# Weights that arrive in halves of a unit, each half waited for and given back by itself

## The chip, the cores and the metric

The kernel runs on one core of a Trainium2 chip. The metric is the device time of one execution in microseconds; lower is better. A core has TensorE (PE in the profile; its weight loads are PEld), VectorE (DVE), ScalarE (ACT), GpSimd (POOL) and SyncE (SP), which here does nothing but issue weight transfers, and 16 DMA engines that move the bytes.

## The reference, cut to what matters

Two layers of a diffusion backbone over 256 tokens of width 1024, in f32. The first layer has attention with Fourier channels and a dense SwiGLU; the second has a gated short convolution and a mixture of eight experts, of which each token goes to two:

```python
def swiglu(h, w_gate, w_up, w_down):
    return (jax.nn.silu(h @ w_gate) * (h @ w_up)) @ w_down

for e in range(N_EXPERTS):                        # 8 experts, D_EXPERT = 3584
    out = out + combine[..., e:e + 1] * swiglu(h, w_gate[e], w_up[e], w_down[e])
```

Every sub-layer is wrapped in normalisations with shift, scale and gate. The work is small beside the weights: the experts alone have 8 x 3 x 1024 x 3584 f32 numbers, 352 MB.

## The kernel before, in words

All large weights stand in DRAM in the order in which they are used, as `stream`: 222 units of 128 partitions x 4096 f32 (`UNIT`), 2 MB each. In SBUF there is `ring`, seven slots of one unit (`RING = 7`); unit n goes to slot n mod 7. SP issues one transfer for a unit. The first seven go out at once; for each later one SP waits until `used[slot]` says that the slot's former unit has been used up. A transfer that lands adds 16 to `landed[slot]`; who reads the unit waits for that. The first 54 units (`BASE`) serve the stages before the experts: modulation, attention, SwiGLU, convolution. Their readers wait with `wait_landed` and give slots back with `used_up`.

Each expert has 21 units (`PER_EXPERT`), three laps of the ring: 14 for gate and up (`gate_up`), then seven for down (`down`). TensorE alone reads them. An expert computes only the tokens that chose it, gathered into `hTe`, padded to one of the widths 64, 96, 128, 144, 160, 192 or 256; TensorE's program has one arm of code for each width and jumps from expert to expert. In the profiled execution the eight experts have the widths 64, 96, 144, 64, 128, 64, 96 and 64, in this order. The data are the same in every run.

Up to width 96 a gate/up unit is done with the tokens as the stationary operand (L1357, reduction index k outermost, two column tiles of 64 for each k, so 16 products at width 64); after every unit its predecessor's result is transposed (L1327). From width 128 on the weights are stationary (L1339, 32 products, output block b outermost, then gate or up, then k). The down units are at L1392: four blocks f of the expert's hidden width in a unit. A product shows as two records of PE. A unit is waited for ahead of its first product by `landed_of`, whose value depends on the expert's number in a register. It is given back late: a gate/up unit by the first product of the next unit (`done_before`), at widths with a 32-token block two units at a time; a down unit by its own last product; the last down unit of an expert by the first product of `combine` (L1420), behind the transposes of the next expert's tokens (L1274).

Within a unit the expert's weights lie so that the first 2048 numbers of each partition are k = 0 to 3 (gate and up) or f = 0 and 1 (down).

Of the kernel before, what the change touches and what calls it, by code (L numbers as in the profile page):

```python
# [21 lines left out]
P = 128  # L22
D = 1024
KD = D // P
# [17 lines left out]
RING = 7  # L42
UNIT = 4096
# [42 lines left out]
BASE = len(ORDER)  # L86
GU_UNITS = NFE // 2
PER_EXPERT = GU_UNITS + NFE // 4
UNITS = BASE + E * PER_EXPERT
assert PER_EXPERT % RING == 0 and len(WIDTHS) <= 8  # L90
LAPS = PER_EXPERT // RING


V_C, V_B0, V_G, V_CONV, V_ROUTER, V_END = 0, 16, 32, 64, 88, 152
# [6 lines left out]
def build(nc, stream, x_in, ctx_in, vecs, consts, rope, dft, gains, ada_b, norm_w, late, out):  # L101
    ctx = ExitStack()
    with ctx:
# [3 lines left out]
        def sem(name):  # L107
            return ctx.enter_context(nc.semaphore(name))

        ring = sb("ring", [P, RING, UNIT])  # L110
# [67 lines left out]
        logit, tmp8, first, second, chosen = (small(16 * i, 8, 8) for i in range(5))  # L178
        slot_of = small(80, 8, 8)

        landed = [sem(f"landed{s}") for s in range(RING)]
        used = [sem(f"used{s}") for s in range(RING)]
        small_in, x_in_s, ctx_in_s, tables_in = sem("small_in"), sem("x_in"), sem("ctx_in"), sem("tables_in")
        rows_in, bias_in, late_in = sem("rows_in"), sem("bias_in"), sem("late_in")
        acc_zero, tables_ok, psum_zero, eps_ok = sem("acc_zero"), sem("tables_ok"), sem("psum_zero"), sem("eps_ok")
# [28 lines left out]

        def wait_landed(eng, what):
            n = AT[what]
            eng.wait_ge(landed[n % RING], 16 * (n // RING + 1))

        def used_up(ins, what):
            ins.then_inc(used[AT[what] % RING], 1)  # L220
# [27 lines left out]
        @block.sync  # L248
        def _(sp):
            sp.dma_start(vec[:, :], vecs).then_inc(small_in, 16)  # L250
            sp.dma_start(cst[:, :], consts).then_inc(small_in, 16)
            sp.dma_start(x[:, :, :], x_in.rearrange("(b p) d -> p b d", p=P)).then_inc(x_in_s, 16)
            for s in range(RING):
                if s == AT["mod", 1]:
                    sp.dma_start(ctx_x, ctx_in.rearrange("(b p) d -> p b d", p=P)).then_inc(ctx_in_s, 16)
                sp.dma_start(ring[:, s, :], stream[s, :, :]).then_inc(landed[s], 16)
            with sp.Fori(1, UNITS // RING) as lap:
                for s in range(RING):
                    sp.wait_ge(used[s], lap)
                    sp.dma_start(ring[:, s, :], stream[lap * RING + s, :, :]).then_inc(landed[s], 16)  # L260
            for s in range(UNITS % RING):
                sp.wait_ge(used[s], UNITS // RING)
                sp.dma_start(ring[:, s, :], stream[UNITS - UNITS % RING + s, :, :]).then_inc(landed[s], 16)


        @block.gpsimd
# [625 lines left out]
        def _(pe):  # L892
# [124 lines left out]
            for n in range(TB * NQ + 5):  # L1017
# [21 lines left out]
                if m >= 0 and m % 2:  # L1039
                    i, b = m // 4, (m // 2) % 2  # L1040
# [234 lines left out]
                                                xn[:, b, (2 * j + i) * P:(2 * j + i + 1) * P], ident)  # L1275
                    last.then_inc(gather_ps, 1)

            def landed_of(e, i):
                n = BASE + i
                pe.wait_ge(landed[n % RING], e * (16 * LAPS) + 16 * (n // RING + 1))  # L1280
                return n % RING

            pe.wait_ge(sel_ok, 1)
            gather()
# [22 lines left out]
            def wide_steps(width):  # L1307

                return [(b, g, k) for b in range(2) for g in range(2) for k in range(KD)] if is_wide(width) else []
# [21 lines left out]
            def gate_up(e, width):  # L1331
                for u in range(GU_UNITS):
                    landed_of(e, u)
                    if u >= 2:
                        pe.wait_ge(e_a, e * GU_UNITS + u - 1)
                    done, count = done_before(width, u), 0
                    for b, g, k in wide_steps(width):
                        w = ring[:, (BASE + u) % RING, k * 512 + g * 256 + b * P:k * 512 + g * 256 + (b + 1) * P]
                        last = pe.matmul(ps[:, 2 * (u % 2) + b, g * SEQ:g * SEQ + width], w, hTe[:, k, 0:width],  # L1339
                                         start=(k == 0), stop=(k == KD - 1))  # L1340
                        if count < len(done):
                            last.then_inc(used[(BASE + done[count]) % RING], 1)
                        count += 1
                    for b, (s0, n) in enumerate([] if is_wide(width) else BLOCKS[width]):
                        tiles = P // n
                        if tiles == 4 and u % 2 == 0:
                            continue
                        bank = 2 * (u % 2) + b
                        for k in range(KD):
                            for r in range(tiles):  # L1350
                                v = u if tiles < 4 else u - 1 + r // 2
                                w = ring[:, (BASE + v) % RING, k * 512:(k + 1) * 512]
                                to = ps[n * r:n * (r + 1), bank, :]
                                if tiles > 1:
                                    w = w.rearrange("p (g c n) -> p g c n", g=2, c=2)[:, :, r % 2, :]
                                    to = to.rearrange("p (g c n) -> p g c n", g=2, c=2)[:, :, 0, :]
                                last = pe.matmul(to, hTe[:, k, s0:s0 + n], w, start=(k == 0), stop=(k == KD - 1))  # L1357
                                if count < len(done):
                                    last.then_inc(used[(BASE + done[count]) % RING], 1)
                                count += 1  # L1360
                    last.then_inc(e_ps, 1)
                    if u == 1:
                        pe.wait_ge(comb_ok, e * 4 + 4)
                    if u and not is_wide(width):
                        turn(e, width, u - 1)

            def down(e, width):
                done, count = done_before(width, GU_UNITS), 0
                blocks = list(enumerate(BLOCKS[width]))
                final = NFE // 4 - 1  # L1370
                for d in range(NFE // 4):
                    s = landed_of(e, GU_UNITS + d)
                    pe.wait_ge(e_a if is_wide(width) else eT_ok, e * GU_UNITS + 2 * d + 2)
                    w = ring[:, s, :].rearrange("p (f n) -> p f n", f=4)
                    if d == final and len(blocks) * 2 - (blocks[-1][1][1] < P) < 4:
                        pe.sem_inc(ye_ps, 4 - len(blocks) * 2 + (blocks[-1][1][1] < P))  # L1376
                    for b, (s0, n) in (blocks[::-1] if d == final else blocks):
                        tiles = P // n
                        if d == 0 and b == 1 and not is_wide(width):
                            pe.wait_ge(eT_ok, (e + 1) * GU_UNITS)  # L1380
                        for h in ((1, 0) if d == final else (0, 1)) if tiles == 1 else (0,):
                            bank = 2 * b + h
                            for f in range(4):
                                j = 4 * d + f
                                u = j // 2 if tiles < 4 else 2 * d + 1
                                c = n * (f % 2 if tiles < 4 else f)
                                a_T = aT_e[:, u, b, c:c + n]
                                if is_wide(width):
                                    a_T = aT_e[:, j // 2, j % 2, s0:s0 + n]
                                for half in (h,) if tiles == 1 else (0, 1):  # L1390
                                    r = half * (tiles // 2) + f % (tiles // 2) if tiles > 1 else 0
                                    last = pe.matmul(ps[n * r:n * (r + 1), 4 + bank, :], a_T,  # L1392
                                                     w[:, f, half * BANK:(half + 1) * BANK],
                                                     start=(j < max(1, tiles // 2)), stop=(j >= NFE - max(1, tiles // 2)))
                                    if count < len(done):
                                        last.then_inc(used[(BASE + done[count]) % RING], 1)
                                    count += 1
                            if d == final:
                                last.then_inc(ye_ps, 2 if (b, width) == (1, 96) else 1)
                        if d < final and b == len(blocks) - 1:  # L1400
                            last.then_inc(used[s], 1)
                        if d == 0 and b == 0 and not is_wide(width):
                            turn(e, width, GU_UNITS - 1)
                    if d == TURN_AFTER:
                        with pe.If(e < E - 1):
                            turn_expert(e)
                if is_wide(width):
                    pe.sem_inc(eT_ps, GU_UNITS)
# [136 lines left out]
```

## Time and profile before

| what | value |
|---|---|
| three runs | 1504.7 us median, 1501.15 to 1507.27 |
| profiled execution | 1503.32 us, span 1501.5 us |
| TensorE busy | 1438.5 us, 96% of the span |
| TensorE weight loads busy | 925.9 us, 62% |
| VectorE, ScalarE, GpSimd busy | 374.8, 249.2, 42.0 us |
| moved by DMA | 476.94 MB, mean 318 GB/s |
| weight transfers | 222 of 2048 KB, median 13.3 us from issue to landing |

The span runs from the first to the last instruction that the profile shows; the time of the execution is 1.8 us longer. "Busy" of TensorE counts overlapping products once. The time to landing includes the time that a transfer stands behind others in its queue.

### The profile page before, as it was taken

How to read it: one execution, taken by the hardware profiler on the slowest of the kernel's cores; microseconds unless marked ns; L12 is line 12 of the kernel's file. 1: busy time of each engine (PE TensorE's matmuls, PEld its weight loads, DVE VectorE, ACT ScalarE, POOL GpSimd, SP SyncE). 2: the span in 40 equal slices, each digit the busy share in tenths (PEclk: the TensorE clock that was granted, in tenths of full speed). 3: DMA queues.
4: the chain of work that ended last, by engine and by line, in shares of the span. 5: the costliest groups of instructions: out<-in, count | busy, mean ns of one | idle time of the engine just before them, and what ended most of it. 6: DMA issues, size and time to landing. Idle time of an engine off the chain costs nothing.

```text
span 1501.5 us, 21814 instructions
## 1 busy us (share of the span) xinstructions
PE 1438.5 (96%) x9384; PEld 925.9 (62%) x9384; DVE 374.8 (25%) x644; ACT 249.2 (17%) x487; POOL 42.0 (3%) x54
## 2 busy tenths in 40 slices
PE   6999999999999979999999999998999999999996
PEld 3456698874588556355369973554996463553452
DVE  3667533420156432021010100211110111210222
ACT  3145210000110022121010000221000121220221
POOL 1000010000000012000000000000000000000000
PEclk9999999999999979999999999999999999999999
DMA  9861676860769529999977776799988799999995
GB/s 379 369 253 74 227 308 247 320 237 4 280 230 353 206 113 404 425 426 427 427 321 262 262 267 230 316 428 424 418 299 309 285 416 429 424 426 428 387 427 241
DMA packets 37101, 476.94 MB, mean 318 GB/s; under 512 B 5923, under 2 KB 6259, under 8 KB 8592
## 3 DMA queue, kind: packets, MB, share of 16 engines
q1 hardware_dynamic: 32800, 467.90, 77.6%
q0 software_dynamic: 3920, 6.53, 1.3%
q8 instruction: 85, 1.39, 0.4%
q10 hardware_dynamic: 288, 1.05, 0.2%
q14 instruction: 8, 0.07, 0.0%
HBM read 478.66 MB, written 2.12 MB: 320 GB/s over the span
## 4 chain that ended last, share of the span: by engine, by line
PE 85%; DMA 9%; DVE 4%; issue 1%; ACT 1%; SPq 0%; DVEq 0%; ACTq 0%
PE ps L1357 23%; PE ps L1339 14%; PE ps L1392 14%; PE ps L1140 10%; DMA ring<-stream 8%; PE ps L1113 8%; PE ps L1191 5%; DVE acc L593 2%; PE ps L1420 2%; PE ps L1327 1%; PE ps L937 1%; PE ps L1035 1%; PE ps L1274 1%; PE ps L997 1%; PE ps L1051 1%
## 5 line engine op out<-in xcount | busy, mean ns | idle before, releaser
L1357 PE MATMUL ps<-ring,hTe 128*64 128x256 f32 (+1 forms) x3584 | 357.6, 382 | 3.0 <-issue 1.7
L1392 PE MATMUL ps<-ring,aT 128*64 128x512 f32 (+2 forms) x1232 | 286.7, 597 | 10.8 <-DMA ring<-stream 9.4
L1357 PEld LDWEIGHTS ps<-ring,hTe 128*64 128x64 f32 (+1 forms) x3584 | 214.2, 130 | 124.0 <-issue 14.6
L1339 PE MATMUL ps<-hTe,ring 128*128 128x144 f32 (+1 forms) x1792 | 213.4, 283 | 7.5 <-issue 7.5
L1339 PEld LDWEIGHTS ps<-hTe,ring 128*128 128x128 f32 x1792 | 213.0, 193 | 9.2 <-issue 9.2
L1392 PEld LDWEIGHTS ps<-ring,aT 128*64 128x64 f32 (+2 forms) x1232 | 97.2, 139 | 190.1 <-issue 177.3
L867 DVE TENSOR_TENSOR aT<-hT,ps 128x512 f32<-128x512 f32 x112 | 77.0, 688 | 507.6 <-ACT hT L499 507.6
L1140 PE MATMUL ps<-hT,ring 128*128 128x256 f32 (+1 forms) x832 | 153.4, 347 | 0.0
L499 ACT ACTIVATE hT<-ps 128x512 f32<-128x512 f32 x112 | 66.9, 597 | 508.3 <-PE ps L1357 301.1
L1140 PEld LDWEIGHTS ps<-hT,ring 128*128 128x128 f32 x832 | 138.1, 191 | 15.7 <-issue 1.0
L1113 PE MATMUL ps<-ring,aT 128*128 128x512 f32 x240 | 104.5, 594 | 0.0
L593 DVE SCALAR_TENSOR_TENSOR acc<-ring,silu_c,acc 128x1024 f32<-128x1024 f32 x80 | 102.7, 1284 | 3.5 <-DMA ring<-stream 0.8
L1191 PE MATMUL ps<-hT,ring 128*128 128x256 f32 (+1 forms) x480 | 83.9, 337 | 0.0
L1191 PEld LDWEIGHTS ps<-hT,ring 128*128 128x128 f32 x480 | 76.2, 191 | 7.9 <-issue 0.5
L1113 PEld LDWEIGHTS ps<-ring,aT 128*128 128x128 f32 x240 | 45.1, 190 | 56.2 <-issue 56.2
L873 DVE COPY acc<-ps 128x512 f32<-128x512 f32 x16 | 10.7, 689 | 257.6 <-PEq L1376 234.9
L513 ACT ACTIVATE acc<-ps 128x512 f32<-128x512 f32 x16 | 9.6, 597 | 265.5 <-PE ps L1392 155.2
L492 ACT ACTIVATE aT<-ps 128x512 f32<-128x512 f32 x84 | 49.9, 594 | 18.2 <-PE ps L1327 18.2
L937 PE MATMUL ps<-ring,hT 128*128 128x512 f32 x96 | 45.5, 632 | 1.1 <-DVE hT L569 1.1
L937 PEld LDWEIGHTS ps<-ring,hT 128*128 128x128 f32 x96 | 19.2, 202 | 25.0 <-issue 23.5
L1327 PEld LDWEIGHTS ps<-cst,aT 128*128 128x128 f32 x98 | 12.5, 139 | 35.2 <-issue 35.2
L332 POOL DMA_INDIRECT xn<-rows_store,token_at x14 | 14.1, 1004 | 700.9 <-PE ps L1274 542.1
(186 smaller groups left out, 688.2 us busy)
## 6 DMA issues: line engine op xcount, KB each, us to landing
ring<-stream SPq DMA_DIRECT2D x222, 2048.0 KB, 13.3
gg<-norm_w POOLq DMA_DIRECT2D x4, 512.0 KB, 11.9
x<-x_in SPq DMA_DIRECT2D x1, 1024.0 KB, 5.8
hTe<-ctx_in SPq DMA_DIRECT2D x1, 1024.0 KB, 22.9
rows_store<-xn POOLq DMA_DIRECT2D x1, 1024.0 KB, 4.4
out<-x ACTq DMA_DIRECT2D x2, 512.0 KB, 2.7
aT<-dft POOLq DMA_DIRECT2D x1, 512.0 KB, 10.6
aT<-rope POOLq DMA_DIRECT2D x1, 256.0 KB, 6.8
```

The costliest lines, as they stand in the source:

```text
L492: act.activation(aT_e[:, u, :, :].rearrange("p b n -> p (b n)"), ps[:, 6 + u % 2, :], ACT.Copy).then_inc(eT_ok, 1)
L499: act.activation(gated_e[:, u % 2, :, :], ps[:, q:q + 2, 0:SEQ], ACT.Silu).then_inc(e_silu, 1)
L593: last = dve.scalar_tensor_tensor(out=dst, in0=slot(what)[:, k * D:(k + 1) * D][:, cols], scalar=silu_c[:, 4 * h + k, 0:1], in1=dst, op0=A ...
L867: dve.tensor_tensor(aT_e[:, u, :, :], gated_e[:, u % 2, :, :], ps[:, q:q + 2, SEQ:2 * SEQ], ALU.mult).then_inc(e_a, 1)
L937: last = pe.matmul(ps[:, blk, :], lhs[:, k, b * P:(b + 1) * P], w[:, k, :], start=(k == 0), stop=(k == KD - 1))
L1113: last = pe.matmul(ps[:, 4 + 2 * b + h, :], lhs(k)[:, b * P:(b + 1) * P], w[:, k % per_unit, h * BANK:(h + 1) * BANK], start=(k == 0), sto ...
L1140: last = pe.matmul(ps[:, j % 4, g * SEQ + t0:g * SEQ + t1], w[:, j % 2, g, k, :], hT[:, k, t0:t1], start=(k == 0), stop=(k == KD - 1))
L1191: last = pe.matmul(ps[:, bank, c + t0:c + t1], w[:, i % 4, k, :], hT[:, k, t0:t1], start=(k == 0), stop=(k == KD - 1))
L1339: last = pe.matmul(ps[:, 2 * (u % 2) + b, g * SEQ:g * SEQ + width], w, hTe[:, k, 0:width], start=(k == 0), stop=(k == KD - 1))
L1357: last = pe.matmul(to, hTe[:, k, s0:s0 + n], w, start=(k == 0), stop=(k == KD - 1))
L1392: last = pe.matmul(ps[n * r:n * (r + 1), 4 + bank, :], a_T, w[:, f, half * BANK:(half + 1) * BANK], start=(j < max(1, tiles // 2)), stop=( ...
L1420: last = pe.matmul(ps[:, 4 + i, :], selT[rows, b, t * P:(t + 1) * P], y_slot[rows, b, y0:y0 + BANK], start=(b == 0), stop=(b == len(blocks ...
```

## The change

A unit is moved by two transfers of 1 MB, columns 0 to 2047 and 2048 to 4095 of every partition, each with a `landed` semaphore of its own. The stages before the experts wait for both halves and give a unit back whole. In the experts TensorE waits for the first half ahead of a unit, and for the second ahead of the first product that reads it (k = 4, or f = 2). The product that is the first past the first half's last use adds to a new semaphore, `first_used[slot]`; SP issues the next first half on that, and the second half on `used[slot]`, in this order in its one queue.

```diff
+HALF = UNIT // 2
+def base_units(s):
+    return (BASE - s + RING - 1) // RING
...
-        landed = [sem(f"landed{s}") for s in range(RING)]
+        landed = [[sem(f"landed{s}_{h}") for h in range(2)] for s in range(RING)]
         used = [sem(f"used{s}") for s in range(RING)]
+        first_used = [sem(f"first_used{s}") for s in range(RING)]
...
         def wait_landed(eng, what):
             n = AT[what]
-            eng.wait_ge(landed[n % RING], 16 * (n // RING + 1))
+            for h in range(2):
+                eng.wait_ge(landed[n % RING][h], 16 * (n // RING + 1))
...
+            def load(n, s, h):
+                sp.dma_start(ring[:, s, h * HALF:(h + 1) * HALF],
+                             stream[n, :, h * HALF:(h + 1) * HALF]).then_inc(landed[s][h], 16)
...
-            with sp.Fori(1, UNITS // RING) as lap:
+            with sp.Fori(1, BASE // RING + 1) as lap:
                 for s in range(RING):
                     sp.wait_ge(used[s], lap)
-                    sp.dma_start(ring[:, s, :], stream[lap * RING + s, :, :]).then_inc(landed[s], 16)
+                    for h in range(2):
+                        load(lap * RING + s, s, h)
...
+            with sp.Fori(BASE // RING + 2, UNITS // RING) as lap:
+                for s in range(RING):
+                    sp.wait_ge(first_used[s], lap - base_units(s))
+                    load(lap * RING + s, s, 0)
+                    sp.wait_ge(used[s], lap)
+                    load(lap * RING + s, s, 1)
...
-            def landed_of(e, i):
+            def landed_of(e, i, h=0):
                 n = BASE + i
-                pe.wait_ge(landed[n % RING], e * (16 * LAPS) + 16 * (n // RING + 1))
+                pe.wait_ge(landed[n % RING][h], e * (16 * LAPS) + 16 * (n // RING + 1))
                 return n % RING
+            def half_done(ins, i):
+                ins.then_inc(first_used[(BASE + i) % RING], 1)
...
                     for b, g, k in wide_steps(width):
+                        if (b, g, k) == (0, 0, KD // 2):
+                            landed_of(e, u, 1)
...
+                        elif (b, g, k) == (1, 1, KD // 2):
+                            half_done(last, u)
...
                         for k in range(KD):
+                            if b == 0 and k == KD // 2:
+                                landed_of(e, u, 1)
...
+                                elif k == KD // 2 and r < len(finished):
+                                    half_done(last, finished[r])
...
                             for f in range(4):
+                                if f == 2 and (b, h) == first_pass:
+                                    landed_of(e, GU_UNITS + d, 1)
...
+                                    elif f == 2 and (b, h) == last_pass and half == h:
+                                        half_done(last, GU_UNITS + d)
```

## Rows read from the trace of the kernel before

**Rows 1.** The page: chain that ended last by engine; costliest groups, L1392.

```profile
PE 85%; DMA 9%; DVE 4%; issue 1%; ACT 1%; SPq 0%; DVEq 0%; ACTq 0%
...
L1392 PE MATMUL ps<-ring,aT 128*64 128x512 f32 (+2 forms) x1232 | 286.7, 597 | 10.8 <-DMA ring<-stream 9.4
```

**Rows 2.** The chain in time, first expert: start us, us, what.

```profile
612.46 1.02 PE ps L1392 x3
...
613.63 23.41 DMA ring<-stream
637.04 0.14 issue
637.18 3.65 PE ps L1392 x16
```

**Rows 3.** The timeline of PE, first expert: start, us, line, count, idle before.

```profile
616.23 10.52 PE L1392 MATMUL ps<-ring,aT 128*64 128x512 f32 x48
627.30 3.65 PE L1392 MATMUL ps<-ring,aT 128*64 128x512 f32 x16 [0.55 <-DMA ring<-stream]
632.19 3.65 PE L1392 MATMUL ps<-ring,aT 128*64 128x512 f32 x16 [1.24 <-DMA ring<-stream]
```

**Rows 4.** The chain in time, fourth, sixth and eighth expert.

```profile
1006.45 1.02 PE ps L1392 x3
...
1029.64 3.65 PE ps L1392 x16
...
1250.12 1.02 PE ps L1392 x3
...
1274.55 3.65 PE ps L1392 x16
...
1461.53 1.02 PE ps L1392 x3
...
1484.60 3.67 PE ps L1392 x16
```

**Rows 5.** The timeline at the first expert's start, all engines.

```profile
558.71 7.13 PE L1357 MATMUL ps<-ring,hTe 128*64 128x256 f32 x64 [1.28 <-DVE hTe L817]
...
562.98 11.93 SPq L260 DMA_DIRECT2D ring<-stream  x4
```

**Rows 6.** Windows: length, busy (records) of five engines, clock, DMA share, GB/s.

```profile
556.00:563.00 7.00, 5.72 (x47) 3.96 (x47) 1.74 (x4) 0.91 (x2) 2.15 (x6) 1.00 0.02 3
...
605.00:637.00 32.00, 29.06 (x163) 11.10 (x159) 2.06 (x3) 3.38 (x7) 0.00 (x0) 1.00 1.01 428
...
1400.00:1407.00 7.00, 6.08 (x36) 3.19 (x32) 3.63 (x7) 3.79 (x6) 0.00 (x0) 1.00 0.96 386
1407.00:1414.00 7.00, 6.21 (x58) 4.34 (x60) 1.44 (x3) 0.60 (x1) 0.00 (x0) 1.00 0.75 274
```

**Rows 7.** DMA queues in 605:637, 1499:1501.5 and 4:5.9: packets, MB, share of 16.

```profile
q1 hardware_dynamic: 945, 13.68, 100.5%
...
q10 hardware_dynamic: 144, 0.52, 51.7%
...
q1 hardware_dynamic: 182, 0.75, 101.0%
```

**Rows 8.** The chain in time from the execution's start.

```profile
1.67 5.85 DMA x<-x_in
...
20.35 34.45 DMA ring<-stream
```

**Rows 9.** The chain in time at the jumps to other widths' code.

```profile
768.70 3.39 issue
772.09 111.49 PE ps L1339 x896
...
1037.11 4.15 issue
...
1406.08 1.71 issue
```

**Rows 10.** Instructions that write the ring: SP's issues, ns min/median/max.

```profile
L260 SPq DMA_DIRECT2D ring<-stream x210: 332/333/1384, 20.4 to 1443.0; - x105
```

More of the change, by code:

```diff
@@ L255, in _ @@
                     sp.dma_start(ctx_x, ctx_in.rearrange("(b p) d -> p b d", p=P)).then_inc(ctx_in_s, 16)
-                sp.dma_start(ring[:, s, :], stream[s, :, :]).then_inc(landed[s], 16)
-            with sp.Fori(1, UNITS // RING) as lap:
+                for h in range(2):
+                    load(s, s, h)
+            with sp.Fori(1, BASE // RING + 1) as lap:
                 for s in range(RING):
                     sp.wait_ge(used[s], lap)
-                    sp.dma_start(ring[:, s, :], stream[lap * RING + s, :, :]).then_inc(landed[s], 16)
+                    for h in range(2):
+                        load(lap * RING + s, s, h)
+            lap = BASE // RING + 1
+            for s in range(RING):
+                if (lap - 1) * RING + s < BASE:
+                    sp.wait_ge(used[s], lap)
+                else:
+                    sp.wait_ge(first_used[s], 1)
+                load(lap * RING + s, s, 0)
+                sp.wait_ge(used[s], lap)
+                load(lap * RING + s, s, 1)
+            with sp.Fori(BASE // RING + 2, UNITS // RING) as lap:
+                for s in range(RING):
+                    sp.wait_ge(first_used[s], lap - base_units(s))
+                    load(lap * RING + s, s, 0)
+                    sp.wait_ge(used[s], lap)
+                    load(lap * RING + s, s, 1)
+            lap = UNITS // RING
             for s in range(UNITS % RING):
-                sp.wait_ge(used[s], UNITS // RING)
-                sp.dma_start(ring[:, s, :], stream[UNITS - UNITS % RING + s, :, :]).then_inc(landed[s], 16)
+                sp.wait_ge(first_used[s], lap - base_units(s))
+                load(lap * RING + s, s, 0)
+                sp.wait_ge(used[s], lap)
+                load(lap * RING + s, s, 1)
         @block.gpsimd
@@ L1348, in gate_up @@
                         bank = 2 * (u % 2) + b
+                        finished = ([] if b < len(BLOCKS[width]) - 1 else [u - 1, u] if tiles == 4 else [u])
                         for k in range(KD):
+                            if b == 0 and k == KD // 2:
+                                landed_of(e, u, 1)
                             for r in range(tiles):
@@ L1376, in down @@
                         pe.sem_inc(ye_ps, 4 - len(blocks) * 2 + (blocks[-1][1][1] < P))
+                    passes = [(b, h) for b, (s0, n) in (blocks[::-1] if d == final else blocks)
+                              for h in (((1, 0) if d == final else (0, 1)) if n == P else (0,))]
+                    first_pass, last_pass = passes[0], passes[-1]
                     for b, (s0, n) in (blocks[::-1] if d == final else blocks):
```

## The prediction

> **What bounds the kernel now.** I read the shares of the chain that ended last first, to see whose time counts. TensorE has 85% of it and weight transfers 9%, and the page's costliest lines put almost all of TensorE's waits for weights at one place, L1392, 9.4 us [rows 1]. So the kernel is bound by TensorE, except where the chain runs through a transfer. Following the chain in time, there are four such stretches among the experts and one at the start. The four lie in the second part of the experts of width 64 (the first, fourth, sixth and eighth). In the first, TensorE leaves the chain at 613.6 and comes back 23.4 us later, when the last of the 21 units has landed [rows 2]. The windows say why: the 16 DMA engines are full there, 1.01 of their time at 428 GB/s, so a unit of 2.097 MB takes 4.90 us [rows 6], while TensorE does a gate/up unit in 7.13 / 2 = 3.57 us [rows 5] and a down unit in about 3.44. An expert of width 64 begins with a full ring, eats the lead of seven units, and has none left for the last few.
>
> How much is lost: in the first expert three down units run in 10.52 us, the last of them taking 3.65, so they start (10.52 - 3.65) / 2 = 3.44 us apart. The seventh would start 5 x 3.44 = 17.2 us after the second, at 633.4; it starts at 637.18, 3.77 us late [rows 2, 3]. From the first down unit on the chain that is 20.95 us without a wait. The same count in the three others gives 1027.40 against 1029.64, 1271.07 against 1274.55, 1482.48 against 1484.60: 2.24, 3.48 and 2.12 us [rows 4]. In all 11.6 us: no more than that can be won from waits for weights among the experts.
>
> **The release half a unit earlier.** When such an expert starts, the ring is full and the DMA engines stand still (0.02 busy before 563) [rows 6]. Now the first transfer goes out at 562.98, after the first product of the second unit [rows 5]. With the change the first half goes out after the ninth of the first unit's 16 products, half a unit or 1.78 us earlier; the second half follows at the old moment, and 1 MB takes 2.45 us, so the stream is not broken between them. All later transfers of that expert come 1.78 us earlier.
>
> **The wait for a half.** The last unit lands at 637.04 and 3.65 us of work follow it [rows 2]. With the change only its second half, 1.83 us, must follow the last landing. That gives back 3.65 - 1.83 = 1.82 us.
>
> **The price: more and shorter packets.** Each partition row of a transfer shrinks from 16 KB to 8 KB, so each of 16 engines moves 16 pieces for a unit in place of 8, and there is one more completion. The trace has no 8 KB rows. Queue 1 in 605 to 637 spends 1.005 x 32 x 16 = 515 engine-us on 13.68 MB, 0.616 us per 16 KB. Two queues move 4 KB rows: the stores of the output, 0.517 x 2.5 x 16 = 20.7 engine-us for 32 times 16 KB, 0.646 us; and the load of x in its first microseconds, 1.010 x 1.9 x 16 = 30.7 for 182 / 4, 0.675 us [rows 7]. Three more packets cost 0.030 to 0.059 us, one 0.010 to 0.020; eight more in a unit 0.08 to 0.16 us. Call this d. Below nothing it can't be, since no byte is saved; zero is the other end. I take 0.08: the stores ran alone from their start to their end, the load of x shared its first microseconds with the start of everything else.
>
> **The sum.** Where the DMA engines set the end, a width-64 expert gains 1.82 + 1.78 - 14 d, since 14 units follow the first release.
> - First expert: 3.60 - 1.12 = 2.48 us, under its 3.77.
> - Fourth: 2.48, but only 2.24 were lost; 2.24.
> - Sixth to eighth are one stream. The engines were idle for 0.04 x 7 + 0.25 x 7 = 2.0 us around 1407, where the ring was full again [rows 6]; slower transfers and an earlier TensorE use that up. So 3.60 + 2.0 - 56 x 0.08 = 1.12 us (limit 3.48 + 2.12).
> - Start: the chain runs 34.45 us through transfers [rows 8], eight units deep, and these stages wait for both halves and give back whole units: a loss of 8 x 0.08 = 0.64 us.
>
> Together 2.48 + 2.24 + 1.12 - 0.64 = 5.2 us. The profiled execution took 1503.3 (span 1501.5 and 1.8 around it), 1.4 under the median of the runs shown. 1503.3 - 5.2 = **1498.1 us**.
>
> **What I cost at nothing.** Each expert gets 21 more waits on TensorE, against a register's value, 168 in all. One such wait already stands at every unit's start: the 896 records of 14 units of width 144 run through in one piece [rows 9], and three down units, with waits between, leave no gap [rows 3]. TensorE's sequencer has them done while earlier products still run. Without that cover each would cost up to the 0.14 us between a landing and the start of the product that waited for it [rows 2], 23.5 us in all. I take zero. SP issues 222 more transfers at 0.33 us [rows 10], 0.7 us for a unit against 4.90; behind SP's new wait for a first half stands the wait for the same slot's second half, which comes later anyway, and nobody else uses that queue. In the experts of width 96, 128 and 144 TensorE is slower than the transfers, and halves that arrive earlier only wait. The stages before the experts use units whole; transfers there are off the chain after 54.8. TensorE stands 3.39, 4.15 and 1.71 us at a jump into another width's code [rows 9]; the added instructions move that code, and those stalls may vanish or grow. I take no change, and up to 4 us either way for the range.
>
> **Rivals.**
> - *The packets cost next to nothing* (d up to 0.03). For: a 16 KB row moves at 26.6 GB/s per engine and the 4 KB stores at 25.4, so the loss with 8 KB may be lost in the noise. Against: both rows of 4 KB are slower. At d = 0 the gains are 3.60 + 2.24 + 5.6 = 11.4 us: 1491.9. At 0.03: 3.18 + 2.24 + 3.92 - 0.24 = 9.1: 1494.2.
> - *The stream gets slower by more than it starts earlier*: the other side. The place is the same packets. With the fourth expert under its limit the sum is 12.8 - 92 d: nothing is left at d = 0.14, and from d = 0.22 (4.5% of a unit) on the kernel is slower by over 7.5 us. At the full loss that 4 KB rows show, 0.059 us per 16 KB or 0.47 per unit, it is 12.8 - 43 = -30 us: 1534. For it: the row of x, half way to that point. A 1 MB transfer by itself took 5.85 us [rows 8], far over 2.45. Against: the row of the stores, at half of x's loss.
> - *Each transfer's fixed part shows.* A 1 MB transfer by itself took 5.85 us from issue to landing [rows 8] and takes 2.45 in a full stream, so 3.40 us are fixed. If the added transfer of every unit paid them, d would be 3.40 and the sum 12.8 - 313 = -300 us: 1803. Against: the last units of the first expert start 4.89 us apart [rows 3], which is no more than their bytes take, so with work queued behind it a transfer pays nothing fixed. The Trainium skill states this rule (DMA: Bandwidth & Descriptors, Anatomy of one DMA, with 2.0 us as the fixed part). By that figure one 2 MB unit would take 6.8 us, an estimate from the page, and the trace of a queue that is never empty doesn't agree.
> - *The waits on TensorE are not hidden.* 168 x 0.14 = 23.5 us lost, 5.2 won: 1521.6. Against: the rows above. For: the products of width 64 follow one another four times as densely as the down products, so the sequencer has less room there; half of it would be 1510.
> - *The change does nothing that counts*: the halves come earlier but queue behind the same bytes, the last unit's wait being set by the stream. Then only 1.82 us in each of four experts minus 92 d remains, 0 within 1 us: 1503.
>
> **How the numbers follow.** Forecast (d from 0.04 to 0.14, gains of 0 to 8 us) 0.50; packets nearly free 0.28; slower stream 0.08; the fixed part 0.02; waits showing 0.04; nothing 0.08. About 0.5% or 7.5 us is what timing can tell from no change. Faster by more takes the cheap packets and a little of the forecast with luck in the code's place: 0.32. Slower by more: slower stream, fixed part and waits, less their mild ends: 0.12. The rest, 0.56, is the same. The likeliest case itself spans 1495 to 1503. The range goes down to the free packets with some luck, 1490, and up to a d of about 0.18, 1508: outside are the far ends of the slower stream and the waits, and the fixed part.
>
> **What would show it.** The four chains through a transfer end with half a down unit, and the waits at L1392 fall from 9.4 us to under 4. In each width-64 expert the first transfer goes out 1.8 us sooner after the first product. The DMA windows at full load show 421 GB/s where they show 428; 412 or less would mean that d is over 0.18 and the sum wrong. Gaps between the records of L1339 or L1357 inside a unit would show the waits. If the three stalls at code jumps differ by several us, that is code, not halves.

## The result, and the profile after

Seventeen executions of each kernel gave a median of 1501.79 us against 1505.98 before. The ratio is 0.9981, with a 95% interval of 0.9972 to 0.9989: 2.9 us won, between 1.7 and 4.2. (The two medians lie 4.2 us apart; the text goes by the ratio and its interval.) The forecast was 5.2. The sign held and the waits fell as foreseen, but the start and the jumps into other code gave back about half of it, and the jumps are no term of the forecast's sum.

The profiled execution after has a span of 1500.1 us, 1.4 under before. The page of the changed kernel, its chain by engine and the group that answers to L1392 (now L1441), beside [rows 1]:

```profile
PE 87%; DMA 5%; DVE 4%; SPq 2%; issue 1%; ACT 1%; DVEq 0%
...
L1441 PE MATMUL ps<-ring,aT 128*64 128x512 f32 (+2 forms) x1232 | 285.6, 596 | 3.0 <-DMA ring<-stream 1.7
```

TensorE's waits for weights at the down units went from 9.4 to 1.7 us (2.3 in a second profile of the changed kernel). The chain of the first expert, which answers to [rows 2] (start us, us, what):

```profile
614.42 1.02 PE ps L1441 x3
...
615.59 22.82 DMA ring<-stream
638.41 0.04 issue
638.45 1.94 PE ps L1441 x8
```

It still runs through a transfer, but half a down unit follows the landing, 8 records in 1.94 us where 16 took 3.65. Next the chain in time at the experts' starts and jumps, of the kernel before; rows that [rows 9] show are left out:

```profile
952.78 7.06 PE ps L1357 x64
...
1196.45 7.06 PE ps L1357 x64
...
1407.79 7.13 PE ps L1357 x64
...
1488.27 0.02 issue
```

and of the changed kernel:

```profile
560.67 7.13 PE ps L1399 x64
...
768.26 3.31 issue
...
951.64 7.13 PE ps L1399 x64
...
1033.97 3.92 issue
...
1193.84 1.38 issue
1195.22 7.13 PE ps L1399 x64
...
1402.61 2.96 issue
1405.58 10.06 PE ps L1399 x64
...
1466.10 20.77 PE ps L1441 x96
```

Cut at these rows, the 1.4 us of the two profiled executions are made up so (us; "won" is before minus after):

| piece | before | after | won |
|---|---|---|---|
| up to the first expert's first product | 558.71 | 560.67 | -1.96 |
| first expert, to the end of its last down unit | 82.12 | 79.72 | 2.40 |
| from there to the first stall at a jump | 127.87 | 127.87 | 0 |
| third expert with its jump | 184.08 | 182.53 | 1.55 |
| stall at the fourth expert | 0 | 0.85 | -0.85 |
| fourth | 84.33 | 82.33 | 2.00 |
| fifth with its jump | 159.34 | 159.87 | -0.53 |
| stall at the sixth | 0 | 1.38 | -1.38 |
| sixth and seventh | 209.63 | 207.39 | 2.24 |
| stall at the eighth | 1.71 | 2.97 | -1.26 |
| eighth, to the end of its last down unit | 80.48 | 81.29 | -0.81 |
| rest | 13.23 | 13.23 | 0 |

The waits that the change attacks gave 2.40 + 2.00 + 2.24 us, and 2.1 more in the eighth expert, which does not wait in this execution: its last six down units run through in 20.77 us, where the last began 2.12 us late [rows 4]. That is 8.7 of the 11.6 us that could be won. The 2.1 are owed in part to the eighth expert's slow first records, told below, which gave the transfers time: in the changed kernel's second profile these records lose 1.68 us in place of 2.93, and a last half unit follows a landing again. The 1.55 us won at the third expert are no merit of the change: 1.47 of them are its 896 records, 111.49 us before and 110.02 after, for which TensorE was granted 0.61 of its clock in the first 3.9 us before and 1.00 after.

What took most of it back stands at three places. The start is late by 2 us where 0.64 were allowed. Three jumps into the code of width 64 stall longer. And the eighth expert's first 64 records need 10.06 us for 7.13: after its stall TensorE ran at half clock. The windows of the changed kernel show that, at full load and at the eighth expert's start (columns as in [rows 6]):

```profile
605.00:637.00 32.00, 31.53 (x184) 12.83 (x182) 3.04 (x5) 4.46 (x8) 0.00 (x0) 1.00 1.02 422
...
1405.00:1412.00 7.00, 6.42 (x32) 3.75 (x34) 0.00 (x0) 0.00 (x0) 0.00 (x0) 0.53 0.91 357
```

The first of the two also gives the price: 422 GB/s for 428, so 4.97 us for a unit of 4.90, d = 0.07.

Two theories for the jumps. **Theory C, contention**: the code comes through the same DMA engines as the weights, and with slots given back early weights move at the moment of the jump. **Theory L, length**: TensorE's code grew by 168 waits and loads later wherever the weights are. Two for the start. **Theory S, share**: GpSimd's loads at the start run beside the weights, and with smaller pieces on the weights' side they take a larger share. **Theory P, price**: the packets cost more there, or SP's queue is full.

### The profile page after: what moved, and what is told of

Read it like the earlier page. It is cut to its first block, busy times and chain, and to the rows that moved or that the text cites. A ratio compares the mean times of both kernels' runs of the same rounds, so it can differ in the third digit from the quotient of the medians.

```text
span 1500.1 us, 22480 instructions
## 1 busy us (share of the span) xinstructions
PE 1439.2 (96%) x9384; PEld 926.3 (62%) x9384; DVE 374.8 (25%) x644; ACT 249.3 (17%) x487; POOL 42.1 (3%) x54
## 3 DMA queue, kind: packets, MB, share of 16 engines
HBM read 478.66 MB, written 2.12 MB: 320 GB/s over the span
## 4 chain that ended last, share of the span: by engine, by line
PE 87%; DMA 5%; DVE 4%; SPq 2%; issue 1%; ACT 1%; DVEq 0%
PE ps L1399 24%; PE ps L1441 16%; PE ps L1376 14%; PE ps L1172 10%; PE ps L1145 8%; PE ps L1223 5%; DMA ring<-stream 5%; DVE acc L625 2%; PE ps L1471 2%; PE ps L1362 2%; SPq L262 1%; PE ps L969 1%; PE ps L1067 1%; PE ps L1306 1%; PE ps L1029 1%
## 5 line engine op out<-in xcount | busy, mean ns | idle before, releaser
L1441 PE MATMUL ps<-ring,aT 128*64 128x512 f32 (+2 forms) x1232 | 285.6, 596 | 3.0 <-DMA ring<-stream 1.7
L1441 PEld LDWEIGHTS ps<-ring,aT 128*64 128x64 f32 (+2 forms) x1232 | 97.0, 139 | 181.3 <-issue 173.3
```

What stands on the lines that cost most here:

```text
L1441: last = pe.matmul(ps[n * r:n * (r + 1), 4 + bank, :], a_T, w[:, f, half * BANK:(half + 1) * BANK], start=(j < max(1, tiles // 2)), stop=( ...
```

## The experiments

Ratios are to the kernel before, with 95% intervals. 0.1% is 1.5 us.

**The code alone.** Whole transfers and returns as before, TensorE's code as changed:

```diff
-                sp.dma_start(ring[:, s, h * HALF:(h + 1) * HALF],
-                             stream[n, :, h * HALF:(h + 1) * HALF]).then_inc(landed[s][h], 16)
+                if h == 0:
+                    sp.dma_start(ring[:, s, :], stream[n, :, :]).then_inc(landed[s][0], 16)
...
-                    sp.wait_ge(first_used[s], lap - base_units(s))
-                    load(lap * RING + s, s, 0)
...
-                pe.wait_ge(landed[n % RING][h], e * (16 * LAPS) + 16 * (n // RING + 1))
+                pe.wait_ge(landed[n % RING][0], e * (16 * LAPS) + 16 * (n // RING + 1))
```

> Transfers and returns are those of before (whole units, one semaphore); TensorE's code is that of the change, with 168 more waits (on what has already landed) and the counts of returned halves, which nobody waits for. Theory C (at a jump the code of the next width comes through the same DMA engines as the weights, so the stalls grew because weights now move at that moment): TensorE stands as before at the jumps to the fourth, sixth and eighth expert, 0, 0 and 1.7 us; time as before, ratio 0.999 to 1.001. Theory L (the longer code loads later, wherever the weights are): stalls of 0.9, 1.4 and 3.0 us as in the changed kernel and the half clock at the eighth, 6 us in all, ratio 1.004. Rival W (the waits themselves cost): gaps inside units and up to 23 us, ratio up to 1.015.

Measured: 1505.76 us, ratio 1.0011 (0.9998 to 1.0023). Its chain, at the sixth and the eighth expert:

```profile
1189.90 3.44 PE ps L1455 x8
1193.33 7.06 PE ps L1383 x64
...
1402.94 2.00 issue
1404.94 7.13 PE ps L1383 x64
```

No stall stands between the combining products (x8) and the sixth expert's first unit, the stall at the eighth is 2.0 us, and the clock is whole. Theory L falls, whose ratio of 1.004 lies outside the interval, and with it rival W, that the added waits themselves cost: 168 waits cost at most 0.2%, and the interval includes no cost at all.

**The price alone.** Halves, but both waited for ahead of a unit and the unit given back whole:

```diff
-            with sp.Fori(1, BASE // RING + 1) as lap:
+            with sp.Fori(1, UNITS // RING) as lap:
                 for s in range(RING):
                     sp.wait_ge(used[s], lap)
                     for h in range(2):
                         load(lap * RING + s, s, h)
...
-                    sp.wait_ge(first_used[s], lap - base_units(s))
-                    load(lap * RING + s, s, 0)
...
                     landed_of(e, u)
+                    landed_of(e, u, 1)
```

> Transfers are halved, but TensorE waits for both halves ahead of every unit and gives units back whole: the price alone. With 0.07 us a unit: start 1.9 us later as in the changed kernel, waits at the down units 1.0 us longer in the first and in the fourth expert, 56 x 0.07 - 2.0 = 1.9 us longer over the sixth to eighth; 5.8 us in all, ratio 1.004. Theory C: no stall at the jumps to the fourth and sixth expert, since slots come back as late as before; at the eighth the stream is behind and busy, so 3 us there and perhaps the half clock, ratio up to 1.007. Theory L: the stalls of the changed kernel, 0.9, 1.4 and 3.0 us.

Measured: 1515.32 us, ratio 1.0070 (1.0054 to 1.0087), 10.5 us slower: the upper end of what was expected. At the sixth expert there is no stall, at the eighth one of 3.14 us, and its first unit pair runs at reduced clock:

```profile
1414.64 3.14 issue
1417.78 8.81 PE ps L1380 x64
```

So the change buys its gains at a price of 0.7%, more than three times what stays. The longer stall at the eighth expert comes with the halves alone, without early returns. The page has TensorE's idle time ahead of the down units, 14.8 us where [rows 1] have 10.8:

```profile
L1421 PE MATMUL ps<-ring,aT 128*64 128x512 f32 (+2 forms) x1232 | 287.4, 597 | 14.8 <-issue 13.4
```

**The wait alone.** As the price alone, with the second half's wait where the change has it:

```diff
                     landed_of(e, u)
-                    landed_of(e, u, 1)
...
+                            if b == 0 and k == KD // 2:
+                                landed_of(e, u, 1)
```

> Halves, with the wait for the second half ahead of the first product that reads it, but units given back whole. Against the price alone (1.007) it gains half a down unit, 1.8 us, at the end of each stretch that the transfers bound: first, fourth, and sixth to eighth expert; 5.5 us, ratio 1.0035. Theory C: no stall at the jumps to the fourth and sixth expert. If the waiting for halves were worth nothing: 1.007.

Measured: ratio 1.0004 (0.9990 to 1.0018). Against the price alone that is 9.9 us, more than the 5.5 expected. The idle time ahead of the down units accounts for 6.0, 8.8 us for 14.8:

```profile
L1425 PE MATMUL ps<-ring,aT 128*64 128x512 f32 (+2 forms) x1232 | 288.1, 597 | 8.8 <-DMA ring<-stream 7.3
```

In the profiles another 1.7 us is the first expert's first 64 records, at full clock here (7.13 us) and at reduced clock there (8.82); nothing in the edit reaches these records. The rest stays open. There is no stall at the fourth and the sixth expert.

**The early return alone.** The changed kernel, with both waits ahead of a unit (the down units alike):

```diff
                     landed_of(e, u)
+                    landed_of(e, u, 1)
...
-                            if b == 0 and k == KD // 2:
-                                landed_of(e, u, 1)
```

> Halves, given back early, but TensorE waits for both ahead of a unit. Against the price alone (1.007) the stream of a width-64 expert starts 1.8 us earlier, in the first, the fourth and the sixth: 5.3 us won; theory C takes 0.9 and 1.4 of them back at the jumps to the fourth and sixth expert: ratio 1.005. Without theory C's stalls 1.0035.

Measured: ratio 1.0024 (1.0011 to 1.0036), 6.9 us better than the price alone, where theory C had allowed some 3: its ratio of 1.005 lies outside the interval, and the time by itself fits the 1.0035 expected without these stalls. In the chain the stall at the sixth expert is there all the same (0.91 us), the one at the fourth isn't. The idle time ahead of the down units is 9.5 us:

```profile
L1437 PE MATMUL ps<-ring,aT 128*64 128x512 f32 (+2 forms) x1232 | 286.5, 596 | 9.5 <-issue 8.0
```

So both parts work. In idle time they give 6.0 and 5.3 us apart, and 11.8 together (14.8 to the changed kernel's 3.0): they add up. By the ratios it is 16.8 us apart and 13.4 together, a difference that the intervals taken together don't show.

**The last slot held.** The changed kernel, but the slot of an expert's last down unit takes both halves at the whole unit's return (the seventh and fourteenth unit of an expert use that slot too, and are held with it):

```diff
+LAST_SLOT = (BASE + PER_EXPERT - 1) % RING
...
                 for s in range(RING):
-                    sp.wait_ge(first_used[s], lap - base_units(s))
+                    if s != LAST_SLOT:
+                        sp.wait_ge(first_used[s], lap - base_units(s))
+                    else:
+                        sp.wait_ge(used[s], lap)
                     load(lap * RING + s, s, 0)
```

> As the changed kernel, but the slot that holds an expert's last down unit takes both halves only when the whole unit is given back, so that no weights are set off early just ahead of a jump. Theory C: the stalls at the jumps to the fourth and sixth expert (0.86 and 1.38 us) go to nearly 0, that at the eighth stays (its engines are busy anyway); 2 us below the changed kernel, ratio to before 0.997. Theory L: TensorE's code is the same, so the three stalls stay as they are.

Measured: 1500.31 us, ratio 0.9971 (0.9962 to 0.9981). The ratio alone doesn't separate it from the changed kernel; the chain does. Neither the fourth nor the sixth expert starts with a stall, that at the eighth is 3.14. The windows over the combining products ahead of the sixth expert, where the jump's code has to arrive, in the kernel before:

```profile
1193.01:1196.45 3.44, 3.44 (x11) 1.25 (x11) 3.19 (x7) 1.99 (x3) 1.98 (x2) 1.00 0.51 107
```

in the changed kernel:

```profile
1190.40:1193.84 3.44, 3.44 (x9) 1.18 (x7) 3.19 (x7) 2.00 (x3) 1.98 (x2) 1.00 0.91 310
```

and with the last slot held:

```profile
1192.11:1195.54 3.43, 3.43 (x10) 1.24 (x11) 3.17 (x7) 2.00 (x3) 1.98 (x2) 1.00 0.46 110
```

The DMA engines are 0.51 busy and TensorE goes on without a stall; 0.91 busy and it stands 1.38 us; 0.46 and it goes on. The code-only kernel reads 0.52 and no stall. Code does come this way: the changed kernel's queues between 1189 and 1197 have a row of their own for it (q8). The kernel before has one too in that window, of one packet.

```profile
q1 hardware_dynamic: 285, 2.06, 76.2%
q0 software_dynamic: 239, 0.28, 9.7%
q8 instruction: 2, 0.03, 1.4%
```

**A whole start.** The 54 units ahead of the experts move whole, the rest as changed:

```diff
+            def load_whole(n, s):
+                sp.dma_start(ring[:, s, :], stream[n, :, :]).then_inc(landed[s][0], 16)
...
-                for h in range(2):
-                    load(s, s, h)
+                load_whole(s, s)
...
-            for h in range(2):
-                eng.wait_ge(landed[n % RING][h], 16 * (n // RING + 1))
+            eng.wait_ge(landed[n % RING][0], 16 * (n // RING + 1))
```

> The 54 units of the stages ahead of the experts move whole, with one wait each; the experts are as in the changed kernel. If the later start of the experts (560.7 for 558.7) comes from the halves there, by any mechanism, it is gone: experts start at 558.7 and the time is 1.9 us below the changed kernel, ratio to before 0.997. If it comes from elsewhere, the start stays at 560.7. GpSimd's loads of norm_w should need 20 us again in place of 14.

Measured: 1498.91 us, ratio 0.9962 (0.9948 to 0.9975). Experts start at 558.47, and norm_w's loads land in 20.3 us again. The DMA issues in 20 to 60 us, changed kernel:

```profile
gg<-norm_w POOLq DMA_DIRECT2D x2, 512.0 KB, 13.7
```

and with the whole start:

```profile
gg<-norm_w POOLq DMA_DIRECT2D x2, 512.0 KB, 20.3
```

**norm_w later.** GpSimd issues these two loads (first used at 142 us) only after the ninth unit has landed; once on the changed kernel, once on the kernel before:

```diff
+            wait_landed(pool, ("ada0", 0, 1))
             for i in range(2):
                 pool.dma_start(gg[:, i, :], ...)
```

> The changed kernel, but GpSimd issues its two early loads of norm_w (1 MB in all, wanted only at 140 us) after the unit behind the ninth, ada0 (0, 1), has landed. Theory S (with rows of 8 KB the weights get a smaller share of the engines while GpSimd's loads with rows of 4 KB run, so these loads end earlier and the eighth unit, which the chain waits for, later): that unit lands 1.05 MB / 0.42 = 2.5 us earlier; experts start near 558.2, ratio to before 0.9965. Theory P (SP's transfers are held up by a full queue, or the packets cost more at the start): the loads of norm_w don't matter, ratio 0.998 as the changed kernel.

> The kernel before with the same later issue of norm_w's loads. Theory S: until its eighth unit landed at 54.85 only part of GpSimd's loads had gone through (0.5 MB less than in the changed kernel), so there is less to win: 0.55 MB / 0.42 = 1.3 us, ratio 0.999. Theory P: whatever it wins here, the changed kernel wins the same by it.

Measured on the changed kernel: ratio 0.9961 (0.9949 to 0.9972). VectorE, which waits for the eighth unit, starts on it at 56.77 in the changed kernel:

```profile
56.77 5.25 DVE L625 SCALAR_TENSOR_TENSOR acc<-ring,silu_c,acc 128x1024 f32<-128x1024 f32 x4 [1.71 <-DMA ring<-stream]
```

and 2.28 us earlier, without waiting, with norm_w later:

```profile
54.49 5.25 DVE L626 SCALAR_TENSOR_TENSOR acc<-ring,silu_c,acc 128x1024 f32<-128x1024 f32 x4
```

The first expert starts at 557.47 for 560.67. On the kernel before: ratio 0.9987 (0.9977 to 0.9996), 2.0 us, where 1.3 were expected; its profiled execution gained nothing at the start. VectorE had waited only 0.84 us for that unit before, and here it came to it without a wait but later, at 55.71 for 54.94. The two ratios differ in the direction of theory S, but their intervals overlap, and the first expert's start differs by up to 2 us between executions with the same start (556.74 to 558.71 in three with whole units and early norm_w, 559.37 to 561.22 in six with halves), so the ratios would not decide it. VectorE's start on the eighth unit does: 54.48 to 54.94 us in those three, 56.56 to 56.92 in those six (in four after a wait of 1.5 to 1.7 us for the unit, in two it came late by itself), and 54.49 with halves and norm_w later. So do norm_w's landing times: what changed at the start is who got the engines, and theory P alone doesn't make those loads 6.6 us faster. A full queue at SP isn't it: twelve issues from 5.8 us on take SP 25.59 us in the changed kernel and 26.21 with norm_w later. The packets' own price stays in the sum beside it.

**All three edits**, and **the changed kernel again** on the same chip:

> Three edits together on the changed kernel: the 54 units ahead of the experts move whole, norm_w's early loads are issued after the ninth unit has landed, and the slot of an expert's last down unit takes both halves when the unit is given back whole. Theory C and theory S: against the changed kernel 1.9 us at the start, up to 0.5 more by the later loads (the first expert starts at 558), and no stall at the jumps to the fourth and sixth expert, 0.9 + 1.4; together 4 to 5 us, ratio to before 0.995. The stall of 3 us at the eighth expert stays. If the edits don't add up: 0.996, as each by itself at best.

> The changed kernel again, on the same chip as the three edits, for a second profile. Theory C: stalls of about 0.9, 1.4 and 3 us at the jumps to the fourth, sixth and eighth expert in this execution too, and norm_w's loads in about 14 us at the start. If they were chance: other values. Ratio 0.998.

Measured: 1499.13 us, ratio 0.9952 (0.9936 to 0.9967), 7.2 us below the kernel before: the lowest ratio of all, and the first expert starts at 556.52. Its interval holds the 0.995 expected if the edits add up and the 0.996 if they don't, so the time doesn't tell which. The stall at the sixth expert is 0.10 us, that at the eighth 3.11. The changed kernel's second time gave 0.9974 (0.9963 to 0.9984). In its profile the stalls are 0.89 us at the sixth and 3.15 at the eighth expert, but none at the fourth, though the engines were 0.88 busy ahead of it. The combining products there take 5.35 us against 3.44, so I take most of the jump to be hidden there, and whether anything shows to be chance. In the five profiles with early returns and no slot held the sixth stalls 0.9 to 1.4 us in each, the fourth 0.8 in two, with the engines 0.88 to 0.92 busy ahead of it in all five.

## Why the prediction was right or wrong

- **What bounds the kernel**: right. The waits lay in the last down units of width 64, and 8.7 of the 11.6 us went, in this execution with the help of a slow start of the eighth expert.
- **The release half a unit earlier**: right. The first expert sends its first transfer 2.40 us after its first product (560.67 to 563.07), where [rows 5] have 4.27: 1.87 us earlier for 1.78.
- **The wait for a half**: right, 1.94 us after the last landing for 3.65. Two of the four chains end so in this profile, all four in the second; in the other two of this one no wait is left.
- **The price of a packet**: right in size, d = 0.07 for 0.08; the rate fell to 422 GB/s for the 421 named. First and fourth expert: 2.40 and 2.00 us for 2.48 and 2.24.
- **The start**: the term "a loss of 8 x 0.08 = 0.64 us" was too small by a factor of three: 1.96 us. The sum counted the weights' own packets and not who shares the engines with them. The Trainium skill says that each DMA engine takes turns between the queues it has work for, packet by packet (DMA: Bandwidth & Descriptors, Queues, rings and completion order). The trace is in line with that: with 8 KB pieces in the weights' turns, the loads of norm_w land in 13.7 us for 20.3.
- **The jumps**: "I take no change, and up to 4 us either way" was wrong. The three stalls that the prediction named went from 3.39, 4.15 and 1.71 us to 3.31, 3.92 and 2.97, and two came where there had been none; into the code of width 64 that is 3.5 us more. Nor was it "code, not halves": the stalls did not move with the code (theory L, which the prediction had in mind) but with the weights in flight: 0, 0 and 1.71 us became 0.85, 1.38 and 2.97. The early return that wins 1.8 us in the stream puts weights ahead of the code. For the sixth expert this is shown from both sides, by the kernel with the same code and whole transfers and by the one that holds the last slot; for the fourth it isn't, since three of the five profiles with early returns and no slot held have no stall there.
- **Sixth to eighth expert**: "1.12 us" came out as 2.24 - 1.38 - 1.26 - 0.81 = -1.21. The stream itself did better than forecast, no wait being left in the eighth in this execution; the two stalls and the half clock after the second took more. Every kernel with halves in the experts has a stall of 2.85 to 3.15 us there and reduced clock behind it; the three with whole units have 1.71, 2.00 and 2.79 us and full clock. I read the stall as the stream, slower by d, being busy when the jump comes: over the combining products ahead of it the engines are 0.96, 0.97 and 1.01 busy in the three, in the order of their stalls, and 0.99 to 1.02 with halves. So whole units can stall nearly as long when the engines are full (2.79 us: the kernel before with norm_w later). No run emptied the engines at that jump, so this part is not shown, and why the clock fell after one stall and not after another stays open.
- **Waits on TensorE at nothing**: right within 0.2%.
- **The fixed part**: it didn't show; it would have made d 3.40, and d is 0.07. The 2.0 us that the prediction set beside this rival are stated by the Trainium skill for DMAs issued from GpSimd (DMA: Bandwidth & Descriptors, Anatomy of one DMA); the weights are issued by SP.

In the profiles the sum's 2.48 + 2.24 + 1.12 - 0.64 = 5.2 came out as 2.40 + 2.00 - 1.21 - 1.96 = 1.2; the fourth expert's stall took 0.85 more, and the third and fifth gave 1.0, which is the third's clock (1.47) less 0.5, and so luck. Of the rivals none took place as it was written. Two steps failed: the start's term, 0.64 us for a measured 1.96, and the jumps, put at nothing for 3.5 us of stalls and 2.9 at reduced clock behind the last. Behind both is the sum's silence on who else uses the engines; for the clock and the eighth expert's stall that is argued, not shown.

## What to carry to other kernels

Moving weights in smaller pieces pays where a stream bounds the end of a stretch and work waits for a whole piece; price it on everything that shares the engines with the stream, small loads and code included, not on its own bytes alone. Keep pieces whole where nobody uses halves, and hold a return back when it would send bulk just ahead of a jump into other code (here the sixth expert's stall went, and the gain in time, 1.5 us, is not clear of the noise). Take the parts apart by experiment: here a price of 0.7% and gains of 0.9% hid behind a difference of 0.2%.

## What the runs showed of the hardware that was not expected

What a jump to other code costs TensorE goes with how busy the DMA engines are. At the sixth expert it is nothing to 0.1 us with the engines 0.44 to 0.52 busy over the combining products ahead of it (seven profiles) and 0.9 to 1.4 us at 0.90 to 0.92 (five). At the third and the fifth, into wider code with the engines full (1.00 and 1.02), it is 3.39 and 4.15 us before the change [rows 9].

After the stall at the eighth expert TensorE was granted 0.53 of its clock over 1405 to 1412 in the changed kernel, mostly 1.2 GHz for 2.4, and 2.9 us were lost by it; the nine profiles with halves have 8.46 to 10.07 us for the 64 records that take 7.13 at full clock. The third expert's 896 records took 111.49 us before, 110.02 after, and 110.02 to 113.03 over the other runs. That is the clock as well: 0.61 over 772.09 to 776 before, 1.00 over 771.57 to 775.50 after. Two almost equal stalls of TensorE stand ahead, 3.39 and 3.31 us, so a profiled pair can differ by 1.5 us here without any cause in the change.
